# Silu of the convolution in the own steps, written as u + u tanh(u): tanh on ScalarE, sum and product on VectorE

## The diff under test

The taps (through the identity that scales them) and the bias rows are halved, so the convolution gives u, half of what it gave. In the far steps Silu takes a scale of 2. From c = NF - 2 on, ScalarE computes tanh(u) into one of two float32 SBUF tiles, and VectorE computes (tanh(u) + 1) u into xbcT in two instructions per unit, reads u from PSUM, and its second instruction frees the banks. The two hand-written table activations around the evictions are gone. VectorE's new work stands after slot 15 and ahead of dv_dec. Two semaphores are merged and their counts adjusted.

```diff
+    cth = [at("cth%d" % i, [128, 2, 2, 128], F32) for i in range(2)]
...
+    CTH = [(c, b) for c in range(NF - 2, NS) for b in corder(c)]
...
@@ ac_silu
-        src = CPAIR[CV[c, n][0]]
-        ac.activation(xbcT[c % 2][:, :, 2 * b:2 * b + 2, :].rearrange("p u a s -> p a u s"),
-                      src.rearrange("p a (u s) -> p a u s", u=2), AF.Silu).then_inc(freesem(c, n), 1)
+        src = CPAIR[CV[c, n][0]].rearrange("p a (u s) -> p a u s", u=2)
+        if c < NF - 2:
+            ac.activation(xbcT[c % 2][:, :, 2 * b:2 * b + 2, :].rearrange("p u a s -> p a u s"), src, AF.Silu,
+                          scale=2.0).then_inc(freesem(c, n), 1)
+        else:
+            k = cth_index(c, b)
+            if k >= 2:
+                ac.wait_ge(*freed(*cth_unit(k - 2)))
+            ac.activation(cth[k % 2][:], src, AF.Tanh).then_inc(s_cth, 1)
+
+    def dv_silu(c, b):
+
+        n = "c%d" % b
+        k = cth_index(c, b)
+        dv.wait_ge(s_cth, k + 1)
+        src = CPAIR[CV[c, n][0]].rearrange("p a (u s) -> p a u s", u=2)
+        for a in range(2):
+            m = dv.scalar_tensor_tensor(out=xbcT[c % 2][:, :, 2 * b + a, :], in0=cth[k % 2][:, a], scalar=1.0,
+                                        in1=src[:, a], op0=ALU.add, op1=ALU.mult)
+        m.then_inc(freesem(c, n), 1)
...
@@ ac_backward
-            if t <= NS:
-                ac_table(AF.Silu)
-                ac_silus(t)
-                ac_table(AF.Exp)
+            ac_silus(t)
...
@@ dv_backward
+            if 1 <= t <= NS:
+                for b in corder(t - 1):
+                    dv_silu(t - 1, b)
             if t < NS:
                 dv_dec(t)
...
@@ constants
-    c[idx, B_I64 + idx % 64] = 1.0
+    c[idx, B_I64 + idx % 64] = 0.5
     for r in (0, 1, 32, 64, 65, 96):
-        c[r, B_R1:B_R1 + 256] = 1.0
+        c[r, B_R1:B_R1 + 256] = 0.5
```

More of the change, by code:

```diff
@@ L196, in _build @@
     s_ws = [sem("ws%d" % b) for b in range(4)]
-    s_dc, s_ab, s_xz, s_sz = sem("dconv"), sem("abc"), sem("xpad_zero"), sem("setup_S_W")
+    s_dc, s_ab, s_sz = sem("dconv"), sem("abc"), sem("setup_pool")
     s_x = [sem("x%d" % u) for u in range(2)]
@@ L205, in _build @@
     s_cf2 = [sem("conv_free%d" % b) for b in range(4)]
-    s_dtf, s_cvb, s_bw = sem("dt_free"), sem("conv_bias"), sem("bw")
+    s_dtf, s_cvb, s_bw, s_cth = sem("dt_free"), sem("conv_bias"), sem("bw"), sem("conv_tanh")
     s_halo, s_xst = sem("halo"), sem("xbc_store")
@@ L311, in freesem, with cth_index, cth_unit @@
         return freed(t, n)[0]
+    CTH = [(c, b) for c in range(NF - 2, NS) for b in corder(c)]
+    def cth_index(c, b):
+        return CTH.index((c, b))
+    def cth_unit(k):
+        c, b = CTH[k]
+        return c, "c%d" % b
     CPAIR = (PJ2[:, :, 0:256], QP[:, 0:2, 0:256], QP[:, 2:4, 0:256], PX[:, :, 0:256])
@@ L805, in ac_xp @@
         else:
-            ac.wait_ge(s_xz, 2)
+            ac.wait_ge(s_sz, 2)
         ac.activation(xpad[t % 2][:, xpos(b):xpos(b) + 2, 2:258], bank(t, n)[:].rearrange("p (a b) -> p a b", a=2),
@@ L969, in dv_xp @@
         else:
-            dv.wait_ge(s_xz, 2)
+            dv.wait_ge(s_sz, 2)
         dv.tensor_copy(xpad[t % 2][:, xpos(b):xpos(b) + 2, 2:258],
@@ L1057, in dv_dec @@
             if J == 0:
-                dv.wait_ge(s_sz, 2)
+                dv.wait_ge(s_sz, 4)
             dv.tensor_copy(wpart(0), both).then_inc(s_wp, 1)
@@ L1166, in dv_backward @@
         dv.wait_ge(s_ab, 2)
-        dv.wait_ge(s_sz, 1)
+        dv.wait_ge(s_sz, 3)
         dv.wait_ge(s_bq, 16)
@@ L1248, in po_backward @@
         for i in range(2):
-            po.memset(xpad[i][:], 0.0).then_inc(s_xz, 1)
+            po.memset(xpad[i][:], 0.0).then_inc(s_sz, 1)
         po.wait_ge(s_cf, 16)
@@ L1254, in po_backward @@
         po.tensor_copy(Wp[:], cb[:, B_WP:B_WP + 128].unsqueeze(1).to_broadcast([128, 4, 128])).then_inc(s_sz, 1)
-        po.wait_ge(s_sz, 1)
-        po.wait_ge(s_xz, 2)
+        po.wait_ge(s_sz, 3)
+        po.wait_ge(s_sz, 2)
         po_rs(1)
@@ L1792, in po_forward @@
         po.memset(Sbf[0][:], 0.0).then_inc(s_Sc2, 1)
-        po.wait_ge(s_sz, 3)
+        po.wait_ge(s_sz, 5)
         po.wait_ge(s_fg, 16)
```

## The computation

```python
xbc = lax.conv_general_dilated(xbc, conv_w..., padding=[(2, 2)], feature_group_count=CONV_CH)
xbc = jax.nn.silu(xbc + conv_b)
xs, Bm, Cm = jnp.split(xbc, [D_SSM, D_SSM + SSM_GROUPS * D_STATE], axis=-1)
...
dt = jax.nn.softplus(dt_raw + dt_bias)
...
p = jnp.exp(logits - m)          # windowed attention, 16 heads
```

## Baseline

| | before |
|---|---|
| median of the runs | 1811.39 us |
| profiled execution | 1805.88 us, span of its slowest core 1804.8 us |
| TensorE matmul busy | 1552.4 us (86%) |
| VectorE busy | 1211.7 us (67%) |
| ScalarE busy | 1168.9 us (65%) |
| one later step of the backward pass (643.1 to 688.4 us) | 45.30 us: TensorE 41.70 busy, ScalarE 33.54, VectorE 31.87 |

### One profiled run, no edit

The page is one execution under the profiler, slowest core; times in us unless marked ns, Lnnn a source line. Parts: engine busy times, 40 slices in busy tenths (PEclk is TensorE's granted clock), DMA queues, the critical chain, the costliest instruction groups (busy, mean ns, idle before and its releaser), DMA issues.

```text
span 1804.8 us, 55421 instructions; the slowest of 8 cores (1783.3 to 1804.8 us)
## 1 busy us (share of the span) xinstructions
PE 1552.4 (86%) x17424; PEld 1014.6 (56%) x17424; DVE 1211.7 (67%) x2397; ACT 1168.9 (65%) x2638; POOL 608.9 (34%) x614
## 2 busy tenths in 40 slices
PE   1588898899999999999999976699999999999895
PEld 0477677776667667667667644244444444444442
DVE  2466575457667767776776664577887888787773
ACT  5466667547777777777776664366666666566663
POOL 1011010011111111111111111366777777677664
PEclk9799999999999999999999977799999999999997
DMA  8789994339988988888986789756766776776763
GB/s 224 195 217 248 267 271 114 90 100 171 178 178 180 176 178 180 185 179 172 179 166 144 140 206 202 215 151 172 182 175 165 184 183 157 177 173 166 164 150 90
DMA packets 489208, 317.82 MB, mean 176 GB/s; under 512 B 417728, under 2 KB 424224, under 8 KB 488224
## 3 DMA queue, kind: packets, MB, share of 16 engines
q1 hardware_dynamic: 488928, 314.28, 75.2%
HBM read 140.13 MB, written 73.40 MB: 118 GB/s over the span
## 4 chain that ended last, share of the span: by engine, by line
PE 45%; DMA 14%; issue 12%; DVE 10%; ACT 8%; SPq 7%; POOL 2%; DVEq 1%; ACTq 0%; POOLq 0%
PE PJ L509 16%; PE PJ L1478 8%; PE PJ L1460 5%; DMA xbc<-xbcs 4%; DMA xf<-x 4%; DMA catT<-catbf 3%; PE QP L656 3%; DVE nm L1095 2%; SPq L403 2%; ACT P L840 2%; PE PX L576 2%; PE QP L1519 2%; PE PX L686 2%; PE QP L664 2%; PE QP L576 1%
## 5 line engine op out<-in xcount | busy, mean ns | idle before, releaser
L509 PE MATMUL PJ<-hT,w_sb 128*128 128x256 bf16 x4128 | 500.8, 276 | 48.4 <-ACT xpad L807 33.5
L509 PEld LDWEIGHTS PJ<-hT,w_sb 128*128 128x128 bf16 x4128 | 390.3, 99 | 141.8 <-issue 84.7
L840 ACT ACTIVATE P<-QP,nm 128x384 bf16<-128x384 f32 (+1 forms) x512 | 290.3, 574 | 139.0 <-DVE nm L1095 138.0
L1095 DVE TENSOR_REDUCE nm<-QP 128x2 f32<-128x770 f32 (+1 forms) x256 | 242.7, 948 | 131.8 <-PE QP L664 124.7
L1478 PE MATMUL PJ<-wo,catT 128*128 128x512 bf16 x1024 | 250.7, 389 | 32.7 <-DMA catT<-catbf 32.3
L1460 PE MATMUL PJ<-wzg,hTc 128*128 128x512 bf16 x1024 | 246.5, 384 | 0.0
L1238 POOL TENSOR_TENSOR rsx<-rsx,cf 128x2 f32<-128x2 f32 x32 | 24.6, 768 | 621.0 <-DVE rsx L962 621.0
L1668 DVE SCALAR_TENSOR_TENSOR Lt<-QP,CBm 128x512 bf16<-128x512 f32 x256 | 175.4, 685 | 59.6 <-ACT QP L1579 52.1
L1478 PEld LDWEIGHTS PJ<-wo,catT 128*128 128x128 bf16 x1024 | 98.8, 99 | 154.1 <-issue 55.1
L1579 ACT ACTIVATE QP<-QP 128x512 f32<-128x512 f32 x256 | 149.0, 583 | 37.6 <-PE QP L1519 33.1
L1460 PEld LDWEIGHTS PJ<-wzg,hTc 128*128 128x128 bf16 x1024 | 99.5, 98 | 119.0 <-issue 8.1
(11 more groups left out here) (157 smaller groups left out, 3010.9 us busy)
## 6 DMA issues: line engine op xcount, KB each, us to landing
xf<-x SPq DMA_DIRECT2D x64, 512.0 KB, 5.5
os<-ob SPq DMA_DIRECT2D x32, 512.0 KB, 5.1
oc<-os SPq DMA_DIRECT2D x32, 512.0 KB, 5.7
xr<-x SPq DMA_DIRECT2D x32, 512.0 KB, 4.7
out<-fin SPq DMA_DIRECT2D x32, 512.0 KB, 3.6
stg<-w_in SPq DMA_DIRECT2D x24, 512.0 KB, 6.4
xbcs<-xbcT SPq DMA_DIRECT2D x32, 384.0 KB, 3.0
xbc<-xbcs SPq DMA_DIRECT2D x32, 384.0 KB, 4.5
```

Of the source, the lines that this page charges most:

```text
L509: m = pe.matmul(out[:, c * 256:(c + 1) * 256].rearrange("p (a b) -> p a b", a=2), w_sb[:, kc, col + c * 128:col + (c + 1) * 128], hT[t % 3 ...
L840: ac.activation(P4[g % 3][:, (q % 2) * 2 + par, c0:384], QK[2 * (q % 2) + par][:, c0:384], AF.Exp, bias=nm[m % 2][:, h:h + 1], accum_out=d ...
L1095: dv.tensor_reduce(nm[m % 2][:].rearrange("p (a b) -> p a b", a=2)[:, :, j], QP[:, b:b + 2, c0:385], axis=mybir.AxisListType.X, op=ALU.max ...
```

## Expected

TensorE, busy 41.70 of 45.30 us in a later step, was taken to bound it except where the chain of waits leaves it. Bank waits 6 plus softplus loads 20 less 5 gave about 1832 us; forecast 1831, range 1806 to 1850.

## Measured

Change in run time: +2.1%.

The kernel after takes 1855.16 us (median of 5 runs) against 1813.81 us before (median of 5). The ratio is then 1.0212, 95% interval 1.0172 to 1.0253: slower, clear of noise, while it stays open whether by more than 2%. The profiled execution took 1855.16 us, its slowest core 1854.1 us. The change costs about 40 us; 1831 us was forecast, 1806 to 1850.

A forecast was written before the change was run, and what follows sets the result against it.

The forecast's parts named there:

- The load comes back in the softplus: Softplus of each later step: without a table for both Ln and tanh, a 1.28 us load returns, 20 us over 16 steps.
- One load is hidden and the other nearly so: End of a step: two table loads of 1.28 us removed, mostly overlapped with TensorE's wait or work, gain only 0.3 us a step.
- The wait for banks: Convolution: fifth and sixth units wait for banks freed by tanh plus two VectorE instructions, 0.35 us a step, 6 us over 17.
- the sum: Whole kernel: 6 us for banks plus 20 for the softplus load less 5 for removed loads, about +20 us: 1832 us.
- The way to the other side, one table for all three functions: Later steps: no load returns, attention's exponentials start 1.3 us earlier, 0.8 us a step won, bank waits hidden: 1798 us.

## Looking back

### Why the time was not as predicted

The main cause of the 2.1% has two parts, each shown by taking it away. One is a table load of 1.28 us, between Exp and Ln of the softplus, in each of 16 steps. The other is the PSUM banks of the convolution, which stay held until VectorE has made the product. With the loads put back around the evictions and the banks freed by the tanh, and VectorE's work kept, the kernel took 1810.11 us, 0.9995 of before. With the load in the softplus alone it was 1.0086 (and 1.0117 with VectorE's part left out altogether), with the held banks alone 1.0152, with both 1.0212. The mean over the eight cores, which moves less from run to run than the slowest core, says the same: against 1799.7 to 1799.9 us before it was 1.3 us more with neither, 20.7 (18.0) with the load alone, 24.0 with the held banks alone, and 39.0 with both.

- **The load comes back in the softplus: right.** The prediction said that no row showed Ln and tanh under one table, and that a load would return between Exp and Ln, at 1.28 us in 16 steps or 20 us. The trace after has exactly 16 loads there. At the full clock the stretch from the softplus's Exp to the second convolution unit went from 11.74 to 13.09 us; the means over 12 steps differ by 1.49 us, by estimate about 22 us over 15 such steps. The way to TensorE was in part another: the prediction had VectorE wait for the Ln, which it does (28.8 us more in all), but ScalarE's exponentials of the attention stand behind the Ln too, and TensorE's scores, those right behind the convolutions left out, waited for them 62 times and 28.7 us in all where it was 33 times and 17.2 us before.
- **One load is hidden and the other nearly so: right, a little small.** With VectorE's part left out and the loads as the change has them, the stretch from the next step's first projection to its softplus was 0.46 us shorter than before (28.95 against 29.41 us), where 0.3 us had been put for the two loads taken out of the step's end.
- **The wait for banks: this step failed.** The term was "the fifth and sixth units wait for banks freed that way: about 0.35 us a step, over 17 steps 6 us". The mechanism is the one that acts, but it was mis-sized by a factor of about three, even at the full clock. With the loads put back and VectorE's part kept, the stretch from the second convolution unit to the next step's first projection took 4.68 us at the full clock against 3.57 before, so 1.11 us a step, by estimate 17 us over 15 such steps. Before, the tight spot was already there: Silu of the second unit ended at 775.78 us and the fifth unit started in the same banks at 776.35, only some 0.15 us after TensorE could have begun it (units follow one another every 0.66 us, and the fourth started at 775.53). There was no slack to hide the product, so its 0.75 us and one more handover came in whole, and the fourth unit started late as well (0.26 us of waiting in the trace after). With the banks freed by the tanh instead, and the product still made from tanh(u) alone, the stretch took 3.61 us and the kernel went from 1.0152 to 0.9995 of before. How it came to 0.35 us the prediction does not say.
- **What the sum left out.** The banks hold the next step too: the first scores after the projection need the last unit's banks. In one step each of the kernel after and of the one with the loads put back, these scores started 0.90 us after the last product's end. With banks freed by the tanh and nothing else altered, the stretch from that projection to the softplus took 29.19 us, and 29.58 us in the kernel after. The sum had no term for the clock either: with the held banks alone the kernel was 27.5 us slower (1837.41 against 1809.93 us), more than the 17 us, and 10 of 13 steps had the lower granted clock in their convolutions where 4 had it before.
- **The way to the other side, one table for all three functions, did not come.** And with the banks held as they were it would not have won: with Ln replaced by tanh, so that no load remained in these steps, the kernel was still at 1.0096 of before.

So the direction was right, and the 24 us that lie between 1831 and 1855 are chiefly the bank term: put at 6 us, and alone worth 24.0 us on the mean of the cores.

The two single effects add up to more than the change (0.86% and 1.52% against 2.12%), and the granted clock in the convolutions, which differed between these kernels, may be why. The split between the parts is therefore known only to some 0.3%, while it is not in doubt that both act and that together they make up the loss.

### What to carry to other kernels

Before you take one function out of a stage to save table loads, list the functions of the whole loop in program order, see which of them one table serves, and see where the loads go that are left. Here 33 of 36 loads were left, and one in each step went from a place where TensorE did not wait for ScalarE to the middle of a dependent chain. And when an eviction is split over two engines, what counts is the time from the matmul's end to the bank's release, against the slack that the ring of banks has, and not the busy share of the engine that takes on the work. Freeing the bank at its first reader removed this loss, but no run shows a kernel that does so and still makes the Silu: the product needs u, which stands only in the bank, and copying it out first would have a price that was not measured.

### What the runs showed of the hardware

- A load placed automatically ahead of its activation stood behind that activation's wait: ahead of 8 of the 17 loads at the first tanh (L844) ScalarE sat idle for 0.29 to 0.85 us until TensorE's convolution came, 4.7 us in all. Where a one-element activation stood in front, the 51 loads of L864 had 0.9 us of idle time before them in all, and the one ahead of the evictions ran while TensorE was still waiting for ob (772.86 to 774.14 us in the step shown, whose second unit starts at 774.22).
- The convolution stretch (second convolution unit to the next projection) comes in two lengths. In the kernel before, it took 3.57 us at a granted clock of 1.00, the 2.4 GHz level, and in other steps 5.07 us at a mean of 0.66, part of it then at 1.2 GHz; both followed a wait for ob. Of the 13 steps between the first and the last, 4 had the lower clock before, 1 in the kernel after, 10 with the loads put back, 8 without VectorE's part, 10 with Ln replaced, and with banks freed by the tanh 6 (loads put back) and 9. A step of before with the lower clock:

```profile
955.29:960.36 5.07, 5.07 (x121) 4.87 (x122) 0.92 (x4) 2.98 (x6) 0.00 (x0) 0.66 0.14 29
```

That is 1.5 us a step, more than either cause here, so two kernels are compared by steps at the same clock. What makes the clock fall in one step and not in the next was not tried, and so it stays open why the kernel with both costs had the fewest such steps.
